# Differential attention: the two softmaxes of a head are subtracted before the transposes

**Profiler page.** One profiled execution on the slowest core, in us unless ns is written; L12 is line 12 of the kernel. 1 busy time (PEld: TensorE's weight loads), 2 busy tenths in 40 slices (PEclk: granted clock), 3 DMA queues, 4 the chain that ended last, 5 costly groups with the idle time before them and its releaser, 6 DMA issues.

```text
span 3096.6 us, 49989 instructions
## 1 busy us (share of the span) xinstructions
PE 2979.3 (96%) x18212; PEld 2588.5 (84%) x18212; DVE 1608.3 (52%) x3091; ACT 1197.9 (39%) x2181; POOL 1083.4 (35%) x702
## 2 busy tenths in 40 slices
PE   7999998999999999999999999999999999999989
PEld 6689866778888888888999888987997989988877
DVE  3899738342222332313038378971114958878861
ACT  3311264342222221313124356761323647666740
POOL 2223020432222235662235334335322454332235
PEclk9999998999999999999999999999999999999999
DMA  4123331431111113342296343405336762221223
GB/s 143 59 99 128 103 81 25 137 116 48 47 47 47 50 51 128 123 144 89 92 223 208 109 120 82 119 21 175 115 109 218 215 160 82 79 72 41 88 83 128
DMA packets 224247, 325.70 MB, mean 105 GB/s; under 512 B 81414, under 2 KB 167302, under 8 KB 221910
## 3 DMA queue, kind: packets, MB, share of 16 engines
q1 hardware_dynamic: 188934, 277.29, 30.0%
q10 hardware_dynamic: 33360, 39.98, 3.8%
q0 software_dynamic: 1792, 6.29, 0.7%
HBM read 229.95 MB, written 93.57 MB: 104 GB/s over the span
## 4 chain that ended last, share of the span: by engine, by line
PE 72%; DVE 8%; issue 2%; ACT 1%; POOL 1%; DMA 1%; SPq 0%; DVEq 0%; POOLq 0%; ACTq 0%; PEldq 0%
PE psum L2280 16%; PE psum L530 13%; PE psum L2061 8%; PE psum L2483 8%; PE psum L1110 6%; PE psum L1079 6%; PE psum L1090 5%; DVE arena L2891 3%; PE psum L794 2%; PE psum L772 2%; PE psum L783 1%; DVE arena L2880 1%; PE psum L1127 1%; PE psum L3250 1%; DVE above_mixer L853 1%
## 5 line engine op out<-in xcount | busy, mean ns | idle before, releaser
L2280 PE MATMUL psum<-parts_ffn 128*128 128x512 f32 x2112 | 482.2, 391 | 3.8 <-DVE parts_ffn L2237 3.8
L2280 PEld LDWEIGHTS psum<-parts_ffn 128*128 128x128 f32 x2112 | 398.4, 189 | 87.2 <-issue 2.2
L530 PE MATMUL psum<-parts_even,parts_ffn 128*128 128x256 f32 x2496 | 304.8, 285 | 2.8 <-DVE parts_ffn L2624 1.6
L530 PEld LDWEIGHTS psum<-parts_even,parts_ffn 128*128 128x128 f32 x2496 | 302.6, 193 | 3.3 <-DVE parts_ffn L2624 2.0
L2350 DVE SCALAR_TENSOR_TENSOR arena<-psum,arena 128x1023 f32<-128x1023 f32 x88 | 112.9, 1283 | 328.2 <-ACT arena L2334 321.9
L530 PE MATMUL psum<-parts_odd 128*128 128x248 f32 x2304 | 269.2, 279 | 2.7 <-DVE parts_odd L2237 1.8
L530 PEld LDWEIGHTS psum<-parts_odd 128*128 128x128 f32 x2304 | 267.0, 189 | 3.8 <-DVE parts_odd L2237 2.0
L576 ACT ACTIVATE arena<-psum 128x256 f32<-128x256 f32 (+2 forms) x240 | 87.7, 376 | 395.6 <-PE psum L530 390.1
L444 PE MATMUL psum<-parts_mixer 128*128 128x512 f32 x912 | 210.7, 391 | 0.3 <-DVE parts_mixer L287 0.3
L444 PEld LDWEIGHTS psum<-parts_mixer 128*128 128x128 f32 x912 | 170.9, 188 | 35.9 <-DVE parts_mixer L287 0.5
L1153 ACT ACTIVATE both<-psum 128x512 fp32r<-128x512 f32 x256 | 140.0, 596 | 109.9 <-PE psum L1090 109.5
(11 more groups left out here) (344 smaller groups left out, 5905.1 us busy)
## 6 DMA issues: line engine op xcount, KB each, us to landing
arena<-ffn_up_b SPq DMA_DIRECT2D x44, 512.0 KB, 3.3
arena<-ffn_down_k SPq DMA_DIRECT2D x44, 512.0 KB, 3.6
arena<-x SPq DMA_DIRECT2D x8, 2048.0 KB, 8.4
arena<-w_in_e SPq DMA_DIRECT2D x13, 1024.0 KB, 6.3
e_tokens<-arena ACTq DMA_DIRECT2D x26, 512.0 KB, 3.0
x<-arena SPq DMA_DIRECT2D x24, 512.0 KB, 3.7
arena<-w_in_o SPq DMA_DIRECT2D x12, 992.0 KB, 6.6
o_tokens<-arena ACTq DMA_DIRECT2D x24, 496.0 KB, 3.1
```

The source lines that it names most:

```text
L530: last = pe.matmul(self.bank(t), self.hT[:, a, k, t * P:(t + 1) * P], self.weights.parts[:, self.weights.slot(s), b, k, :], start=(k, a, b ...
L2280: last = pe.matmul(self.core.psum[:, 4 * u + 2 * s + h, :], parts[:, s, a, k, :], self.hT[:, b, k, h * HALF:(h + 1) * HALF], start=(k, a, ...
```

**Old kernel.**

| What | Value |
|---|---|
| Median of three runs (lowest, highest) | 3094.26 us (3091.19, 3096.95) |
| The profiled execution: its own time, its span | 3096.95 us, 3096.6 us |
| TensorE (PE) busy in the span | 2979.3 us, 96% |
| VectorE (DVE), ScalarE (ACT), GpSimd (POOL) busy | 1608.3, 1197.9, 1083.4 us (52%, 39%, 35%) |
| Chain that ended last, share of PE | 72% |
| First score product of `diff` (L1079) starts | 2527.7 us |
| Last result of `diff` (L1229) starts | 2745.6 us |

**Reference program.**

```python
def one(args):                      # over 128-query blocks
    a, b = args
    s1 = jnp.einsum('bqhd,bkhd->bhqk', a, k1).astype(jnp.float32) * scale
    s2 = jnp.einsum('bqhd,bkhd->bhqk', b, k2).astype(jnp.float32) * scale
    p = jax.nn.softmax(s1, axis=-1) - lam * jax.nn.softmax(s2, axis=-1)
    return jnp.einsum('bhqk,bkhd->bqhd', p.astype(v.dtype), v)
...
od = diff_attend_blocks(qd[:, :, :, 0], qd[:, :, :, 1], kd[:, :, :, 0], kd[:, :, :, 1],
                        vd, lam, D_HEAD ** -0.5)
od = rmsnorm_2(od, g_sub_d) * (1.0 - lam_init)
o = jnp.concatenate([oc.reshape(B, S, -1), od.reshape(B, S, -1)], -1) * jax.nn.silu(gate)
return o @ w_out
```

**Change tried.** A new class, `DiffAttention`, takes the place of `WideAttention` for `diff`. It goes through 32 steps, one for each head and tile of queries. In a step both score tiles of the head are formed, each in its own pair of PSUM banks, and exponentiated; VectorE forms `ratio = -lambda * sum1 / sum2` and then `p0 = p1 * ratio + p0` over 128x1024. That one tile is transposed, split into parts and multiplied with the values, and the result is scaled by `1 / sum1`. The exponent of the first softmax is shifted by a bounded constant, which `GainScales` forms. `DiffCombine` loads one result a head and no longer subtracts. `pairs` is half as wide. The new program is written out step by step, not looped. The preparation of `latent` by GpSimd moves into the last four steps.

```diff
+class DiffAttention:
...
+    def gpsimd(self, pool):
+        hold(pool, self.loads_after + self.first_free)
+        self.part_queries(pool, 0, 0)
+        self.part_keys(pool, 0, 0)
+        hold(pool, self.rest_free)
+        self.part_queries(pool, 0, 1)
+        self.part_keys(pool, 0, 1)
+        self.part_values(pool, 0)
+        for m in range(self.M):
+            i, t = divmod(m, TT)
+            if t == 4 and i >= 1:
+                self.store(pool, i - 1)
+            if i + 1 < self.HEADS:
+                if t in (0, 2):
+                    self.part_queries(pool, i + 1, t // 2)
+                if t in (1, 3):
+                    self.part_keys(pool, i + 1, t // 2)
+                if t == 6:
+                    self.part_values(pool, i + 1)
+            elif t in (4, 5, 6, 7):
+                self.ahead[t - 4](pool)
+            if t in self.BY_POOL:
+                self.combine(pool, m)
+        self.store(pool, self.HEADS - 1)
+    def scores(self, pe, m, c):
+        (i, t), u = divmod(m, TT), 2 * m + c
+        if t == 0:
+            pe.wait_ge(self.parted[c], 4 * i + 4)
+        if u >= 2:
+            pe.wait_ge(self.expd, u - 1)
+        queries, high, low = self.qk[i % 2][c][:, 0, t * P:(t + 1) * P], self.qk[i % 2][c][:, 1], self.qk[i % 2][c][:, 2]
+        for b in range(2):
+            for keys in (high, low):
+                last = pe.matmul(self.core.psum[:, 2 * c + b, :], queries, keys[:, b * HALF:(b + 1) * HALF], start=keys is high, stop=keys is low)
+        last.then_inc(self.scored, 1)
+    def turn(self, pe, m):
+        self.wait_combined(pe, m)
+        for h in range(2):
+            if m:
+                pe.wait_ge(self.low_out, 2 * (m - 1) + h + 1)
+            for j in range(4):
+                b = 4 * h + j
+                last = pe.transpose(self.core.psum[:, 4 + h, j * P:(j + 1) * P], self.p0[:, m % 2, b * P:(b + 1) * P], self.core.ident)
+            last.then_inc(self.turned, 1)
+    def attend(self, pe, g, h):
+        i = 2 * g // TT
+        high, low = self.vp[i % 2][:, 0], self.vp[i % 2][:, 1]
+        if h == 0:
+            pe.wait_ge(self.v_parted, 2 * i + 2)
+            if g:
+                pe.wait_ge(self.taken, g)
+        pe.wait_ge(self.low_out, 4 * g + 3 + h)
+        for b in range(4 * h, 4 * h + 4):
+            for n, (values, part) in enumerate(((high, 0), (high, 1), (low, 0))):
+                last = pe.matmul(self.core.psum[:, 6, 0:2 * P], values[:, b], self.pT[:, g % 2, part, b], start=(b, n) == (0, 0),
+                                 stop=(b, n) == (KT - 1, 2))
+        if h == 1:
+            last.then_inc(self.attended, 1)
...
+    def tensor(self, pe):
+        M = self.M
+        hold(pe, self.pe_after)
+        self.scores(pe, 0, 0)
+        for m in range(M + self.LAG):
+            if 0 <= m - 2 < M:
+                self.turn(pe, m - 2)
+            if m < M:
+                self.scores(pe, m, 1)
+            g, h = divmod(m - 4, 2)
+            if 0 <= g < M // 2:
+                self.attend(pe, g, h)
+            if m + 1 < M:
+                self.scores(pe, m + 1, 0)
+            if h == 0 and 0 <= g - 1 < M // 2:
+                self.back(pe, g - 1)
+    def exps(self, act, m, c):
+        if c == 0:
+            act.wait_ge(self.shifted, m + 1)
+            if m >= 2:
+                act.wait_ge(self.turned, 2 * (m - 2) + 2)
+            dst, bias = self.p0[:, m % 2], self.bias[:, m % 2:m % 2 + 1]
+        else:
+            act.wait_ge(self.neg_ready, m + 1)
+            if m >= 2:
+                self.wait_combined(act, m - 2)
+            at = 2 * (m % 2) + 1
+            dst, bias = self.p1[:, m % 2], self.nmax[:, at:at + 1]
+        src = self.core.psum[:, 2 * c:2 * c + 2, :].rearrange("p a b -> p (a b)")
+        act.activation(dst, src, ACT.Exp, bias=bias, accum_out=self.total[:, m % 8, c:c + 1]).then_inc(self.expd, 1)
...
+    def scalar(self, act):
+        M = self.M
+        hold(act, self.act_after)
+        for m in range(M + self.LAG):
+            if 0 <= m - 2 < M:
+                self.high(act, m - 2)
+            if m < M:
+                self.exps(act, m, 0)
+            if m % 2 == 0 and 0 <= m - 6 < M:
+                self.take(act, (m - 6) // 2)
+            if m < M:
+                self.exps(act, m, 1)
+    def peak(self, dve, m, c):
+        u, at = 2 * m + c, 2 * (m % 2) + c
+        dve.wait_ge(self.scored, u + 1)
+        if m >= 2:
+            dve.wait_ge(self.expd, u - 3)
+        src = self.core.psum[:, 2 * c:2 * c + 2, :].rearrange("p a b -> p (a b)")
+        spot = self.nmax[:, at:at + 1]
+        dve.tensor_reduce(spot, src, AX.X, ALU.max, negate=True).then_inc(self.neg_ready if c else self.peaked, 1)
+        if c == 0:
+            dve.wait_ge(self.peaked, m + 1)
+            dve.tensor_scalar(self.bias[:, m % 2:m % 2 + 1], spot, self.neg_shift, None, ALU.add).then_inc(self.shifted, 1)
+    def weigh(self, dve, m):
+        dve.wait_ge(self.expd, 2 * m + 2)
+        dve.reciprocal(self.inv[:, m % 8], self.total[:, m % 8]).then_inc(self.inverted, 1)
+        dve.wait_ge(self.inverted, m + 1)
+        if m >= 2:
+            self.wait_combined(dve, m - 2)
+        dve.tensor_scalar(self.ratio[:, m % 2:m % 2 + 1], self.total[:, m % 8, 0:1], self.inv[:, m % 8, 1:2], self.neg_lam,
+                          ALU.mult, ALU.mult).then_inc(self.ratio_ready, 1)
+    def combine(self, engine, m):
+        engine.wait_ge(self.ratio_ready, m + 1)
+        engine.scalar_tensor_tensor(out=self.p0[:, m % 2], in0=self.p1[:, m % 2], scalar=self.ratio[:, m % 2:m % 2 + 1],
+                                    in1=self.p0[:, m % 2], op0=ALU.mult, op1=ALU.add).then_inc(self.combined[m % TT in self.BY_POOL], 1)
+    def low(self, dve, m, h):
+        dve.wait_ge(self.high_out, 2 * m + h + 1)
+        dve.tensor_tensor(self.part_of(m, 1, h), self.turned_half(h), self.part_of(m, 0, h).bitcast(F32),
+                          ALU.subtract).then_inc(self.low_out, 1)
...
+    def vector(self, dve):
+        M = self.M
+        hold(dve, self.act_after)
+        for m in range(M + self.LAG):
+            if m < M:
+                self.peak(dve, m, 0)
+            for h in range(2):
+                if 0 <= m - 2 < M:
+                    self.low(dve, m - 2, h)
+            if m < M:
+                self.peak(dve, m, 1)
+            if 0 <= m - 1 < M:
+                self.weigh(dve, m - 1)
+                if (m - 1) % TT not in self.BY_POOL:
+                    self.combine(dve, m - 1)
+            if m % 2 and 0 <= m - 7 < M:
+                self.finish(dve, (m - 7) // 2)
...
 class DiffCombine:
...
-        self.xs = core.take(TT, 2 * self.DV)
+        self.xs = core.take(TT, self.DV)
...
     def combine(self, dve, i):
-        link = Chain(dve, self.combined, 4 * i)
+        link = Chain(dve, self.combined, 3 * i)
         dve.wait_ge(self.loaded, 16 * i + 16)
         dve.sem_inc(self.begun, 1)
-        link(dve.scalar_tensor_tensor(out=self.first(), in0=self.second(), scalar=self.neg_lam, in1=self.first(),
-                                      op0=ALU.mult, op1=ALU.add))
...
-        diff.ahead = latent.start_gpsimd
+
+        def latent_scores(s):
+            def piece(pool):
+                if s == 0:
+                    latent.open_parts(pool)
+                    hold(pool, diff.even_set_free)
+                latent.part_scores(pool, 0, s)
+            return piece
+
+        diff.ahead = [latent_scores(0), lambda pool: latent.part_values(pool, 0, 0),
+                      latent_scores(1), lambda pool: latent.part_values(pool, 0, 1)]
```

More of the change, by code:

```diff
@@ L997, in start_gpsimd, with open_parts @@
         self.started = True
+    def open_parts(self, pool):
+        hold(pool, self.loads_after)
+        for s in range(2):
+            pool.sem_inc(self.parted[s], 1)
+        self.started = True
     def gpsimd(self, pool):
@@ L1231, in vector, with __init__, wait_combined, sync @@
         self.run(dve, lambda step: (step(peak, 0), step(low, -2), step(inverse, -3), step(finish, -6)), self.vector_aside)
+class DiffAttention:
+    HEADS, DQ, DV, LAG = 4, 64, 128, 8
+    BY_POOL = ()
+    def __init__(self, core, name, q, k, v, out, neg_lam, neg_shift, loads_after, first_free, rest_free, pe_after, act_after, own, sets, shared):
+        self.core, self.q, self.k, self.v, self.out = core, q, k, v, out
+        self.neg_lam, self.neg_shift = neg_lam, neg_shift
+        self.loads_after, self.first_free, self.rest_free = loads_after, first_free, rest_free
+        self.pe_after, self.act_after, self.ahead = pe_after, act_after, []
+        self.M = self.HEADS * TT
+        self.pT, self.p0 = shared
+        there = [shaped(a, (3, S)) for a in sets[0:2]], sets[2].rearrange("p (a t d) -> p a t d", a=2, d=P)
+        here = [own.take(3, S, dtype=F32R) for c in range(2)], own.take(2, TT, P, dtype=F32R)
+        self.qk, self.vp = [there[0], here[0]], [there[1], here[1]]
+        self.p1 = own.take(2, S)
```

(150 more changed lines are left out.)

**Estimate beforehand.** VectorE was to replace TensorE as the limit in `diff`: about 20 us saved over 32 steps, 5 lost in the fill, perhaps 3 gained and 2 lost in the latent stage, summed as about -17 us: 3077 us, likely 3064 to 3091.

**After the run.** Change in run time: -0.79%.

The changed kernel takes 3069.93 us (median of four runs, 3066.51 to 3072.63) against 3092.8 us for the kernel before (the median, now of four runs): 22.9 us less, a ratio of 0.9921 with a 95% interval of 0.9907 to 0.9935.

What follows compares the result with a forecast made beforehand.

Steps and rivals of the forecast that it cites:

- The latent stage gains perhaps 3 us: Latent stage, behind `diff`: loses four VectorE subtractions of 1.27 us each, perhaps 3 us of time.
- VectorE becomes the limit, at 5.8 us a step: Each `diff` step: VectorE's maxima, low parts, new subtraction and small operations take 5.8 us, above TensorE's and ScalarE's work.
- TensorE's work (4.5 us): Each `diff` step: score products, eight transposes, twelve value products and turning back take about 4.5 us, against 6.7 before.
- 32 x (6.44 - 5.8) saves 20 us: The 32 steps of `diff`: each falls from 6.44 us a pair of tiles to 5.8, saving about 20 us.
- The fill, about 5 us: Start of `diff`: both query/key sets must be parted before the first step can end, about 5 us more.
- The wait of the latent stage for its later preparation, 2 us: Latent stage: its own preparation comes later, perhaps 2 us of wait.
- The rival, TensorE at 1.2 GHz for long stretches: `diff` steps: partly idle TensorE clocked down, about 8.5 us a step, kernel near 3130 us; chance of slower overall 0.10.

**Why the prediction was right, and what made its sum.**

Forecast were 3077 us and a gain of 17 us; measured are 3069.93 us and 22.9. The direction and the change of the limit were right, but the terms were not: in `diff` less was won than forecast, behind it far more, and the errors partly cancelled. That the time came within 7 us of the forecast is partly luck.

**The main cause has two parts.** Differential attention itself became 9.5 us shorter (218.2 to 208.7 us), since a pair of score tiles now needs half of the transposes and value products; it also started 1.7 us sooner after the projection, where the old kernel's first scores had waited 2.2 us for GpSimd. The other half of the gain, 11.9 us, is the latent stage (247.1 to 235.2 us): the subtraction that `DiffCombine` ran on VectorE between its tiles is gone. Taking only that subtraction out of the old kernel cut the latent stage to 235.5 us and the time by 14.1 us; putting an operation of its size back into the new kernel cost 6.9 us of time, 6.6 us in that stage. The first part depends on the execution: in the profiled one with that operation put back, differential attention ran the same program and took 213.5 us, 4.8 more; 3.6 of these were lost before its eighth step, in which time the clock was 0.50 to 0.72 for 30 us.

**"The latent stage gains perhaps 3 us" was the mis-sized term.** The prediction gave the four subtractions 1.27 us each, 5.1 in all, and took 2 off without a reason, as if TensorE's work hid part of them. It hid none. Five operations of `DiffCombine` back to back, a burst, held VectorE for 4.1 us (2775.75 to 2779.89 us), and TensorE stood 1.58 us behind it; with four it stood 0.25. Over the stage the operation made these waits 5.9 us longer in the old kernel (where one of the four subtractions took 1.9 us) and 5.0 in the new one with it put back. The rest went with the granted clock. Behind the wait it fell to 0.71 in a window of 5 us, and eight products took 2.06 us instead of 1.20. The old kernel has four such dips and lost 5.7 us beyond the waits; the new one with the operation put back has one and lost 1.6; without the subtraction there is none in either. So a dip goes with about 1.5 us, and the difference between 6.6 and 11.6 us is mostly the number of dips. What decides whether a wait is followed by a dip stays open.

**"VectorE becomes the limit, at 5.8 us a step" was right for one step of two.** The steady step measured 5.72 us on average. Halving the difference on VectorE (3055.48 us) shortened every other step by 0.55 us and left the others at 5.70; adding a microsecond of value products to each step (3083.71 us) lengthened only those others, to 6.66. In these ScalarE takes out the previous result behind its own exponential, the value products wait for that, the next scores stand behind the products in TensorE's order, and the next maximum waits for the scores. The prediction counted TensorE's work (4.5 us) but not its order. The two limits happen to lie within 0.1 us of each other (5.68 and 5.76), so the forecast of the step held, by luck in half of the steps.

**"32 x (6.44 - 5.8) saves 20 us" had two errors.** The old pair took 6.67 us in the steady state, since the 6.44 averaged over the quick first tiles; the saving of a steady step is 0.95 us. But the 30 steps from the second to the last took 6.0 us each, not 5.72: together 8.3 us over. 6.8 us of that are four differences that took 2.46, 3.41, 3.45 and 2.66 us while GpSimd split the next head's queries into parts; the prediction had priced this operation from a place where it ran alone, 1.27 us.

**The fill, about 5 us, was about right**: TensorE stood 5.5 us for the second query and key set. Up to the last row maximum the stage won 13.2 us (206.1 to 192.9) against the 15 that the steps and the fill make in the prediction. **The way out of the stage was not in the sum**: from its last maximum to the first score of `latent` it takes 15.9 us, where it took 12.1. **The wait of the latent stage for its later preparation, 2 us, did not come**: its first parts were ready 4.7 us before they were needed (2721.2 against 2725.95 us).

**The rival, TensorE at 1.2 GHz for long stretches, came for short ones only.** The clock was granted 0.66 in the fill and in the 10 us behind it, 0.83 in the next 10, 0.83 once later, around two of the differences that GpSimd held up, and 0.87 at the end of the stage; in the steady part of `diff`, with TensorE busy 107 of 140 us, it was 0.99. Two waits of some 1.2 us in every other step left it at 1.00 elsewhere. Its price, 3130 us, would be about 20 of the 32 steps at 8.5 us instead of 5.8; the prediction does not say how many it meant.

Not tried: the GpSimd contention by itself, with the parting moved away from the differences.

**What to carry to other kernels.**

Before a removed operation is priced below its own time, look whether the engine that sets the pace waits behind it; here that wait fell by the operation's whole length, and in the old kernel the granted clock behind the wait was worth as much again. When work moves to another engine, check each engine's order over two steps as well as its sum, since a loop may have one limit in odd steps and another in even ones. Take the time of a two-input Vector operation from a stretch in which GpSimd is as busy as it will be.

**What the runs showed of the hardware.**

In this kernel a Vector operation with two inputs in SBUF and GpSimd's work on SBUF hold each other up. The timeline of the kernel after, both engines, then an undisturbed difference:

```profile
2573.98 2.38 POOL L1308 TENSOR_TENSOR diff_even<-diff,diff_even 64x1024 fp32r<-64x1024 f32 x1
2574.03 3.41 DVE L1493 SCALAR_TENSOR_TENSOR both<-diff,diff,both 128x1024 f32<-128x1024 f32 x1
2576.43 1.92 POOL L1313 CAST diff_even<-diff 128x1024 fp32r<-128x1024 f32 x1
...
2587.40 1.28 DVE L1493 SCALAR_TENSOR_TENSOR both<-diff,diff,both 128x1024 f32<-128x1024 f32 x1
```

The difference (VectorE, L1493) starts 0.05 us behind GpSimd's subtraction and ends 1.1 us after it, nearly one undisturbed length; GpSimd's cast, 1.04 us alone, then takes 1.92. The Trainium skill ("SBUF — State Buffer", section "Who interferes with whom") says that a Vector instruction with two SBUF inputs contends with a GpSimd instruction that reads SBUF, and that one with at most one SBUF input, outside the modes that use both ports, does not. The trace agrees: the low parts, with one input in SBUF, stayed between 0.679 and 0.694 us throughout, and the maxima, from PSUM, between 1.208 and 1.228.

In the kernel before, TensorE's clock fell behind single waits of 1.4 to 1.6 us in an otherwise busy stage (0.71 in the window at 2780 us), yet another wait of 1.57 us, at 2903 us, was followed by transposes of 1.25 us, at the full clock. The Trainium skill ("TensorE: Matmul & The Clock Gate", section "HAM oscillation — how this bites in real kernels") tells of a kernel whose waits between bursts of products, longer than these, lower the clock again behind every one. The trace agrees for some of the waits here and not for others of the same length.
